# Loads paced by the value chunks' k tiles, and value chunks of 7, 5 and 4 heads, in a forgetting-attention layer

**Trace summary.** How to read it: one execution, slowest core, us unless ns; L and a number is a source line. 1 busy time by engine, 2 the same in 40 slices (tenths; PEclk the granted TensorE clock), 3 DMA queues, 4 the chain that set the end, 5 groups by cost and what they waited for, 6 DMA issues and landing times.

```text
span 286.6 us, 4309 instructions; the slowest of 8 cores (284.2 to 286.6 us)
## 1 busy us (share of the span) xinstructions
PE 280.5 (98%) x1668; PEld 246.6 (86%) x1668; DVE 143.9 (50%) x276; ACT 146.5 (51%) x225; POOL 124.8 (44%) x77
## 2 busy tenths in 40 slices
PE   7999999999999999999999999999999999999994
PEld 7999999999999988888787878878787878888684
DVE  1586337215830366482635455373536445656783
ACT  2575796124411385655624335374454537685471
POOL 3000002920300233507954564549598674989000
PEclk9999999999999999999999999999999999999999
DMA  7999994372046249782411605052182704658102
GB/s 157 295 321 319 312 313 148 89 262 75 2 120 256 75 128 267 274 240 99 136 50 38 220 3 183 1 171 88 38 291 98 231 6 174 201 209 287 49 1 74
DMA packets 17573, 45.14 MB, mean 158 GB/s; under 512 B 2288, under 2 KB 3712, under 8 KB 17552
## 3 DMA queue, kind: packets, MB, share of 16 engines
q1 hardware_dynamic: 16816, 44.32, 47.8%
q10 hardware_dynamic: 432, 0.53, 0.7%
q0 software_dynamic: 304, 0.02, 0.2%
HBM read 44.25 MB, written 0.60 MB: 157 GB/s over the span
## 4 chain that ended last, share of the span: by engine, by line
PE 95%; DMA 2%; DVE 1%; ACT 1%; issue 0%; DVEq 0%
PE ps L704 45%; PE ps L604 32%; PE ps L788 6%; PE ps L754 2%; PE ps L768 2%; PE ps L727 2%; PE ps L745 2%; DMA x_head<-g_and_x 2%; PE ps L774 1%; ACT v L969 0%; PE ps L809 0%; PE ps L796 0%; PE ps L733 0%; PE ps L661 0%; PE ps L803 0%; DVE lpcb L1177 0%
## 5 line engine op out<-in xcount | busy, mean ns | idle before, releaser
L704 PE MATMUL ps<-xh,wsp 128*128 128x512 f32 x224 | 80.4, 409 | 0.0
L704 PEld LDWEIGHTS ps<-xh,wsp 128*128 128x128 f32 x224 | 42.1, 188 | 10.5 <-issue 2.6
L704 PE MATMUL ps<-xl,wsp 128*128 128x512 f32 x112 | 43.9, 392 | 0.0
L604 PE MATMUL ps<-wsp,xh 128*128 128x336 f32 (+2 forms) x192 | 42.7, 327 | 0.7 <-ACT xh L844 0.7
L604 PEld LDWEIGHTS ps<-wsp,xh 128*128 128x128 f32 x192 | 33.4, 195 | 1.0 <-issue 1.0
L604 PE MATMUL ps<-wsp,xl 128*128 128x336 f32 (+2 forms) x96 | 27.4, 326 | 0.0
L587 POOL TENSOR_TENSOR vs<-v,vs 128x512 fp32r<-128x512 f32 x16 | 19.1, 1199 | 11.0 <-ACT vs L946 10.9
L704 PEld LDWEIGHTS ps<-xl,wsp 128*128 128x128 f32 x112 | 21.2, 189 | 2.7
L951 ACT ACTIVATE lpcb<-lpcb,nmax 128x512 f32<-128x512 f32 x16 | 11.2, 725 | 23.2 <-DVE nmax L1141 23.2
L1110 DVE TENSOR_TENSOR ps<-ps,rstd_b 128x512 f32<-128x512 f32 x14 | 9.7, 695 | 24.8 <-PE ps L704 24.8
L788 PEld LDWEIGHTS ps<-vs,pt 128*128 128x128 f32 (+7 forms) x256 | 20.4, 144 | 1.5 <-DVE pt L1151 0.5
(11 more groups left out here) (200 smaller groups left out, 607.5 us busy)
## 6 DMA issues: line engine op xcount, KB each, us to landing
wraw<-w_units SPq DMA_DIRECT2D x28, 512.0 KB, 5.9
lpcb<-w_units SPq DMA_DIRECT2D x13, 512.0 KB, 5.9
lpcb<-x_n SPq DMA_DIRECT2D x8, 512.0 KB, 11.1
lpcb<-scratch SPq DMA_DIRECT2D x8, 512.0 KB, 5.1
v<-x_t SPq DMA_DIRECT2D x5, 512.0 KB, 12.7
lpcb<-scratch SPq DMA_DIRECT2D x16, 128.0 KB, 3.2
wraw<-w_units SPq DMA_DIRECT2D x4, 384.0 KB, 6.8
wraw<-w_units SPq DMA_DIRECT2D x4, 320.0 KB, 9.7
```

The costliest lines, as they stand in the source:

```text
L604: return mm(ps[:, t, 0:w], (xh, xl)[S_HALF[e]][:, k, t * P:(t + 1) * P], w_cols(u, M_HALF[e], slice(k % 2 * w, (k % 2 + 1) * w)), start=(k ...
L704: i = mm(into, lhs, rhs, start=(first and e == 0 and kind != "G"), stop=(last and e == MMS - 1))
```

**Timings so far.**

| | before |
|---|---|
| measured time, median of 2 | 288.78 us |
| the profiled execution's own time | 288.35 us |
| span in the profile, slowest core (284.2 to 286.6 over the cores) | 286.6 us |
| TensorE busy | 280.5 us (98%) |
| VectorE, ScalarE, GpSimd busy | 143.9, 146.5, 124.8 us |
| chain that ended last | TensorE 95%, DMA 2%, VectorE 1%, ScalarE 1% |
| TensorE idle, longest waits | 1.1 us (constants at the start), 0.7 us (first x part) |
| granted TensorE clock | 0.997 to 1.000 on every core |

**Computes.**

```python
h = rmsnorm(x, ln_pre)
q, k, v, z, fl = split(h @ w_in)                 # w_in is 1024 x 4112, fl has 16 columns
cum = cumsum(log_sigmoid(fl + b_f), over tokens)
logits = q @ k.T * 64 ** -0.5 + cum[query] - cum[key]     # causal, by head
o = softmax(logits) @ v
y = (o * silu(z)) @ w_out
x = x + rmsnorm(y, ln_post)
x = x + (p @ ple_w_proj) * sigmoid(x @ ple_w_gate + ple_b_gate)
```

**Modification.** The value chunks become 7, 5 and 4 heads wide (464, 320 and 256 columns) where they were 5, 5 and 6 (336, 320 and 384). A new semaphore `v_tile` counts finished k tiles of the value stage, and SyncE waits for it (`reached(c, k)`) before it issues each of the loads of that stage. The token-major rows of x (`load_rows`, for the norm) go among them, one at a time. The split places of the units before K 1 rotate through eight places where they rotated through five. ScalarE and VectorE split seven Q units ahead of their drains of chunk 2 (`EARLY_Q`) where they split four. The load of xq_t and its scaling come later; the key units 2 and 3 and the late key units are asked for later. The sum of matmuls and what they compute stay.

```diff
--- before.py
+++ after.py
@@ -40,8 +40,8 @@
 M_HALF = (0, 1, 0)
 
 
-CHUNK_HEADS = (5, 5, 6)
-HEAD_AT = (0, 5, 10)
+CHUNK_HEADS = (7, 5, 4)
+HEAD_AT = (0, 7, 12)
 CHUNKS = len(CHUNK_HEADS)
 CHUNK_W = [n * HD + (HEADS if c == 0 else 0) for c, n in enumerate(CHUNK_HEADS)]
 
@@ -54,7 +54,7 @@
             for part in ((slice(0, HALF), slice(HALF, T)) if k in HALVED else (slice(0, T),))]
 STAGES = 4
 KK = KT // 2
-EARLY_END = 2 * KK - 1
+EARLY_END = KK + 2
 
 
 UNITS = ([("V", c, i) for c in range(CHUNKS) for i in range(KK)]
@@ -74,7 +74,7 @@
 
 FIRST_Q = UNIT["Q", 0, 0]
 
-SPLIT_AT = (["A", "B", "kt1", "pt", "vs"] * len(UNITS))[:FIRST_K]
+SPLIT_AT = (["A", "B", "kt1", "pt", "vs", "spare", "kt0", "qt"] * 3 + ["B", "A", "kt1", "pt", "spare"])
 FROM_K = {
     ("K", 1, 0): ("A", 2), ("K", 2, 0): ("B", 0), ("K", 3, 0): ("A", 1), ("K", 4, 0): ("B", "ends"), ("K", 5, 0): ("A", 0),
     ("E", 1, 0): ("xqt", 1), ("Y", 0, 0): ("spare", 2), ("K", 6, 0): ("B", "ends"), ("Y", 1, 0): ("v0", 0),
@@ -83,7 +83,8 @@
     ("G", 0, 1): ("x6", "ends"), ("G", 0, 2): ("x3", 2), ("G", 0, 3): ("x7", "rstd"), ("G", 1, 0): ("A", 0),
     ("G", 1, 1): ("kt0", "mids"), ("G", 1, 2): ("spare", 1), ("G", 1, 3): ("v4", "ends")}
 SPLIT_AT += [FROM_K[u][0] for u in UNITS[FIRST_K:]]
-RAW_AT = [u % 3 if u < FIRST_Q else (0, 1, 2, "lp", "cb")[(u - FIRST_Q) % 5] if u < FIRST_K else FROM_K[UNITS[u]][1]
+EARLY_Q = 7
+RAW_AT = [u % 3 if u < FIRST_Q + 6 else ("lp", "cb", 0, 1, 2)[(u - FIRST_Q - 6) % 5] if u < FIRST_K else FROM_K[UNITS[u]][1]
           for u in range(len(UNITS))]
 
 
@@ -147,7 +148,7 @@
 
 
 EXTRA = ([], [], [], [("E", 1, 0), ("Y", 0, 0)], [("Y", 1, 0), ("Y", 0, 1)], [("Y", 1, 1)])
-LOADS = ([("K", 5, 0)], [("E", 1, 0), ("Y", 0, 0)], [("K", 6, 0)], [("Y", 1, 0), ("Y", 0, 1)],
+LOADS = ([("K", 4, 0)], [("K", 5, 0), ("E", 1, 0)], [("Y", 0, 0), ("K", 6, 0)], [("Y", 1, 0), ("Y", 0, 1)],
          [("K", 7, 0), ("Y", 1, 1), ("Y", 0, 2), ("Y", 1, 2)], [("Y", 0, 3), ("Y", 1, 3)])
 
 
@@ -172,20 +173,21 @@
     def load(*units):
         out.extend(("load", UNIT[u]) for u in units)
 
-    split(*(("Q", 1, i) for i in range(KK)))
+    split(("Q", 1, 3), ("Z", 0, 0), ("Z", 0, 1))
     out += [("group", "Q", 0, k) for k in range(KT)] + [("q_drain", 0)]
-    split(*(("Z", 0, i) for i in range(KK)))
+    split(("Z", 0, 2), ("Z", 0, 3), ("K", 0, 0))
     out += [("group", "Q", 1, k) for k in range(KT)] + [("q_drain", 1)]
-    split(("K", 0, 0), *(("Z", 1, i) for i in range(KK)))
+    split(*(("Z", 1, i) for i in range(KK)))
     out += [("group", "Z", 0, k) for k in range(KT)] + [("q_turn",), ("q_split",), ("z_gate", 0)]
     fill(KT)
     split(("K", 1, 0))
-    load(UNITS[FIRST_K + 3])
     out += [("mask", 0)]
     fill(KT)
     out += [("group", "Z", 1, k) for k in range(KT)] + [("z_gate", 1)]
     out += [("v_split", 0), ("p_load",)]
+    load(("K", 2, 0))
     fill(LEAD)
+    load(("K", 3, 0))
     for pr in range(PAIRS - 1):
         h0, h1 = 2 * pr, 2 * pr + 1
         out += [("logits", pr), ("v_split", h1)]
...
@@ -438,6 +441,10 @@
 
             return w_in[RAW_AT[u]], 16 * sum(RAW_AT[w] == RAW_AT[u] for w in range(u + 1))
 
+        def tile_done(c, k):
+
+            return (v_tile, (KT - 1) * c + k + 1) if k < KT - 1 else (v_ready, (c + 1) * TT)
+
         def used(u):
 
             kind, n, i = UNITS[u]
@@ -447,8 +454,10 @@
                 return ple_ready, 2
             if kind != "E" and i == KK - 1:
                 return (v_ready, (n + 1) * TT) if kind == "V" else ({"Q": q_ready, "Z": z_ready, "Y": y_ready, "G": g_ready}[kind], n + 1)
+            if kind == "V":
+                return tile_done(n, 2 * i + 1)
             inner = [w for w in range(u + 1) if UNITS[w][0] == "E" and UNITS[w][1] < PK - 1
-                     or UNITS[w][0] not in "KE" and UNITS[w][2] < KK - 1]
+                     or UNITS[w][0] not in "KEV" and UNITS[w][2] < KK - 1]
             return w_used, len(inner)
 
         @block.sync
@@ -490,41 +499,78 @@
             sp.dma_start(w_raw(0)[:, FIRST_COLS], w_units[0, :, FIRST_COLS]).then_inc(w0_in, 16)
             sp.dma_start(v[:, 0, FIRST_PARTS[2]], x_t[0, :, FIRST_PARTS[2]]).then_inc(x0_in[2], 16)
             sp.dma_start(w_raw(0)[:, LATER_COLS], w_units[0, :, LATER_COLS]).then_inc(w_in[RAW_AT[0]], 16)
-            for i, (k, part) in enumerate(X_PIECES):
-                if i:
-                    sp.dma_start(v[:, k, part], x_t[k, :, part]).then_inc(x_in[i], 16)
-                if k in (1, 3) and part.stop == T:
-                    load_unit((k + 1) // 2)
+            def load_x(k):
+                for i, (k_, part) in enumerate(X_PIECES):
+                    if k_ == k and i:
+                        sp.dma_start(v[:, k, part], x_t[k, :, part]).then_inc(x_in[i], 16)
+
+            def reached(c, k):
+                sp.wait_ge(*tile_done(c, k))
+
+            load_x(1)
+            load_unit(1)
+            load_x(2)
+            reached(0, 0)
+            load_x(3)
+            reached(0, 1)
+            load_unit(2)
+            load_x(4)
+            reached(0, 2)
+            load_x(5)
+            load_rows(0)
+            reached(0, 3)
             load_unit(3)
+            load_x(6)
+            reached(0, 4)
+            load_x(7)
+            load_rows(1)
+            reached(0, 5)
             load_unit(4)
-            for t in range(STAGES):
-                load_rows(t)
-            for u in range(KK + 1, 2 * KK):
-                load_unit(u)
-            for t in range(STAGES, TT):
-                load_rows(t)
-            sp.dma_start(xq_first[:], xq).then_inc(xq_in, 16)
-            sp.dma_start(xq_raw[:].rearrange("p (k n) -> p k n", k=KT), xq_t).then_inc(xq_t_in, 16)
+            load_rows(2)
+            reached(0, 6)
+            load_unit(5)
+            load_rows(3)
+            reached(0, 7)
+            load_rows(4)
             sp.dma_start(bf[:], f_bias).then_inc(bf_in, 16)
             sp.dma_start(b_cols[:], b_gate).then_inc(b_in, 16)
-            for u in range(2 * KK, FIRST_Q):
-                load_unit(u)
-            sp.dma_start(mask_sb[:], mask).then_inc(mask_in, 16)
-            for u in range(FIRST_Q, FIRST_Q + 3):
-                load_unit(u)
+            reached(1, 0)
+            load_unit(6)
+            sp.dma_start(xq_first[:], xq).then_inc(xq_in, 16)
+            reached(1, 1)
+            load_rows(5)
+            reached(1, 2)
+            load_rows(6)
+            load_unit(7)
+            reached(1, 3)
+            load_rows(7)
+            reached(1, 4)
+            load_unit(8)
+            reached(1, 5)
+            load_unit(9)
             sp.wait_ge(rstd_turned, 1)
             for b in range(P // 32):
                 sp.dma_start(rstd_row[:, 32 * b:32 * b + 32], rstd_sq[32 * b:32 * b + TT, 1]).then_inc(rstd_out, 16)
             sp.wait_ge(rstd_out, 16 * (P // 32))
             sp.dma_start(rstd_b[:].rearrange("p (t n) -> p t n", t=TT),
                          rstd_row.rearrange("(o t) n -> o t n", o=1).to_broadcast([P, TT, P])).then_inc(rstd_in, 16)
+            reached(1, 7)
+            sp.dma_start(xq_raw[:].rearrange("p (k n) -> p k n", k=KT), xq_t).then_inc(xq_t_in, 16)
+            load_unit(10)
+            reached(2, 0)
+            sp.dma_start(mask_sb[:], mask).then_inc(mask_in, 16)
+            load_unit(11)
+            for u in range(FIRST_Q, FIRST_Q + 3):
+                reached(2, u - FIRST_Q + 1)
+                load_unit(u)
             sp.wait_ge(gate_dve, 6)
             sp.dma_start(scratch, gate_work[0]).then_inc(gates_out, 16)
             sp.wait_ge(gates_out, 16)
-            for u in range(FIRST_Q + 3, FIRST_K + 3):
-                if u == FIRST_K + 1:
-                    load_bias(0)
+            for u in range(FIRST_Q + 3, FIRST_K + 1):
+                if u < FIRST_Q + 7:
+                    reached(2, u - FIRST_Q + 1)
                 load_unit(u)
+            load_bias(0)
             for what, *a in ORDER:
                 if what == "bias":
                     load_bias(a[0])
...
@@ -642,8 +687,8 @@
                             m = v_product(c, k, t, e)
                         if k == KT - 1:
                             m.then_inc(v_ready, 1)
-                    if k % 2 and k < KT - 1:
-                        m.then_inc(w_used, 1)
+                    if k < KT - 1:
+                        m.then_inc(v_tile, 1)
 
 
             pe.wait_ge(const_set, 1)
@@ -816,11 +861,11 @@
             def split_hi(u):
                 act.wait_ge(*loaded(u))
                 before = prior(SPLIT_AT, u)
-                if before is not None:
-                    act.wait_ge(*used(before))
-                elif SPLIT_AT[u] == "kt0":
+                if SPLIT_AT[u] == "kt0" and u >= FIRST_K:
                     act.wait_ge(late_ready, PAIRS - 1)
                     act.wait_ge(early_ready, HEADS - 2)
+                elif before is not None:
+                    act.wait_ge(*used(before))
```

(65 more changed lines are left out.)

**Forecast.** TensorE was taken to set the time (95% of the chain of waits). 288.8 - 1.2 (start) + 0.5 (scaling) + 6.5 (stop behind chunk 2) + 0.5 (clock) = 295.1 us; 295.0 us was predicted, range 290.5 to 298.5.

**After the run.** New time over old: 1.0433, so slower.

The kernel after took 301.71 us (median of 11 runs, 300.34 to 303.64), beside 288.87 us (median of 10) for the one before on the same chips: 1.0433 times as long, interval 1.0399 to 1.0466. It is slower by 12.8 us by the medians and 12.5 by the ratio; 295.0 us was forecast, with a range up to 298.5.

What follows compares the result with a forecast made beforehand.

Steps and rivals of the forecast that it cites:

- one long stop of TensorE: Behind value chunk 2: TensorE stands 6.5 us for the last Q unit's load, its split, two ScalarE drains and hand-overs.
- the clock after that stop: After the stop behind chunk 2: 0.5 us allowed for TensorE's clock coming back, which no row showed.
- the load: Load of the last Q unit split ahead of the drain of chunk 2: say 4.5 us, quickest 3.8, median 5.9.
- The reason given for the late load: Last early Q unit's load waits for k tile 7 of chunk 2, so for the end of the chunk.
- VectorE's longer scaling of value columns: Seam of chunks 0 and 1: VectorE scales 3584 columns instead of 2560, 3.9 us instead of 2.82; 0.5 us counted.
- The matmuls cost the same in sum: Value chunks: 0.418 ns per column over a fixed 13 ns, so equal sums before and after; 120 ns at 256 columns.
- The start: First tiles of the value stage: wider first products and fewer loads in the way give back about 1.2 us.
- Nothing was recovered later: After the stop behind chunk 2: later work is TensorE bound and recovers nothing.

**Why the prediction was wrong.**

The way was right and the size was not: slower was forecast, 295.0 us with 298.5 at the most, and 301.71 us was measured against 288.87 us. The time was lost by one long stop of TensorE: behind value chunk 2 it stood 7.1 us, and at a lowered clock it lost 2.7 us more, 9.8 of the 12.4 us of the slowest core. Two steps of the prediction failed: it put 0.5 us for the clock after that stop, where 2.7 were measured, and it put nothing for ScalarE's wait behind chunk 0, which cost 2.0 us and 1.5 us of clock.

**The main cause, named correctly.** The change makes ScalarE split seven Q units before it drains value chunk 2, where it split four. From the start of chunk 2 (79.43 us) it is 28.2 us to the landing of the seventh unit (102.49 + 5.13 = 107.62), and the chunk now takes 23.05 us. TensorE stood 7.1 us (6.4 to 7.9 over the cores), for which 6.5 was said; the load took 5.13 us, for which 4.5 was said. With only the seven put back to four, the rest of the change kept, that stop vanished on all cores and the kernel took 294.5 us, 1.0212 times before in place of 1.0433. Waits of 1.0 to 2.9 us for later splits came in its place.

**The reason given for the late load was only the last of several.** The prediction laid it on one wait: the load of the seventh unit waits for the last k tile of chunk 2. It did, and was issued when the chunk ended. But with the waits of the last four Q loads dropped, the kernel still took 299.6 us and TensorE stood 6.0 to 7.8 us. In the changed kernel the fifth and sixth unit were also split after the end of the chunk (at 104.81 and 106.07 us, end 102.49). Behind the last wait stands a row of dependences. Value units 10 and 11 and the first three Q units are held for k tiles and issued 29 to 36 us later than before. ScalarE and GpSimd split units 10 and 11 only after ScalarE's part of the forget gates, which start when chunk 1 ends. The third Q unit can be loaded only then. VectorE stood 3.7 us for a copy of xq that ScalarE makes behind its split of that unit. Only then did VectorE split the second and third Q units, and so the raw place for the sixth came free at about 100.2 us. The new widths take 10.3 us off chunk 2, the very time in which this row must run. With the old widths, the last waits dropped and the wait behind chunk 0 repaired, the stop was 1.0 to 3.1 us, though the kernel still took 296.2 us. With the new widths and the loads from value unit 8 on freed, it was 3.6 to 5.2 us and the kernel took 298.8 us; there VectorE was held by the gates and xq themselves.

**The clock after the stop: 0.5 us allowed, 2.7 us measured.** The granted clock fell to 0.50 while TensorE stood, which is the 1.2 GHz level, and after the restart it read 0.52 in the stretch from 110 to 115 us with 13 matmuls where 23 fit. The first 72 Q matmuls took 19.04 us (18.4 to 19.1 over the cores) and not 16.36. By the Trainium skill, "TensorE: Matmul & The Clock Gate", Part 1, a hardware monitor halves TensorE's clock when it has been idle and restores it after steady work. The trace agrees: 0.50 in the stop, 1.00 from 115 us.

**A stop that was missed: behind chunk 0.** ScalarE now squares token-major tile 3 ahead of the drain of chunk 0, and its load (issued behind k tile 6, landed 4.84 us later) ends after the chunk. TensorE stood 2.0 us on the slowest core, 0.9 to 2.1 over all, and on the slowest core the clock fell after it for 1.5 us more. With that square moved behind the drain the stop was gone (0.2 us at most); the two times of that variant, 298.6 and 301.5 us, don't settle what it is worth. This is the same pattern as the large one, and the prediction didn't look for it at the other seam.

**What didn't come.** The prediction charged 0.5 us to VectorE's longer scaling of value columns at the seam of chunks 0 and 1. The two seams after chunks 0 and 1 show no wait of TensorE for VectorE in the changed kernel.

**What held.** The matmuls cost the same in sum: 120 ns at 256 columns, 23.05 us for chunk 2. The start gave back 1.1 us (1.2 said), as a remainder that no run isolates. Nothing was recovered later: 170.5 and 170.4 us from the end of the first 72 Q matmuls on.

**What the sum came to.** Said: -1.2 + 0.5 + 6.5 + 0.5 = +6.3. Measured on the slowest core: -1.1 + 2.0 + 1.5 + 7.1 + 2.7 + 0.2 = +12.4. The missing 6.1 us are the unseen stop with its clock (3.5), the clock after the large one (2.2) and the stop itself (0.6), less the 0.5 that didn't come, with 0.3 of small differences.

**Open.** With both stops repaired the kernel took 293.3 us, 1.0174 times before (1.0107 to 1.0241), with 0.8 to 3.1 us of waits for Q and Z splits on every core. With the held loads freed and value units 10 and 11 split earlier as well, those waits were gone on the four cores read (0.3 us on one), but a new stop of 1.4 to 3.2 us behind chunk 1 came with that edit, and the kernel took 293.7 us in one run. So the late loads and splits made those waits; which of the two, and whether undoing both without the new stop gives the time of before, stays open. The waits for k tiles in chunk 0 and the eight split places were in every variant, so their share is not measured.

**What to carry to other kernels.**

Work that an engine does ahead of a drain in its program order has to be in before the drain, and with it the loads it reads: for each seam, add up the time from the event that starts that row (here the end of chunk 1, which starts the gates) to the landing of the last unit, and hold it against the time of the stage. Shortening a stage shortens that time even when the matmul work in sum is the same. When a late load has several waits before it, dropping the last one shows little: follow the raw place, who frees it and what that engine does first. A stop of several us on TensorE can cost more than itself (7.1 us cost 9.8 here); count the matmuls of the next stretches, since the busy share stays full at half the clock.

**What the runs showed of the hardware.**

- The same short stop lowers the clock at one time and not at another. Behind chunk 0, 2.0 us of standing on core 4 were followed by a clock of 0.66 from 50 to 55 us and 29.93 us for the 192 matmuls; on core 0, 2.1 us of standing were followed by 1.00 and 28.40 us (the row below is core 0's, with 36 matmuls where core 4 had 26). With four Q units ahead, one core of four that stood 2.0 or 2.1 us fell (29.93 us again).

```profile
50.00:55.00 5.00, 5.00 (x36) 5.00 (x35) 0.00 (x0) 1.25 (x3) 1.10 (x2) 1.00 0.23 60
```

- GpSimd's subtraction of a 128x512 shape is slowed beside VectorE. In the kernel with the freed loads and seven Q units, timeline of core 3:

```profile
69.53 3.88 DVE L1075 TENSOR_TENSOR v<-v,col 128x3584 f32<-128x3584 f32 x1
70.05 5.78 POOL L590 TENSOR_TENSOR wsp<-wraw,wsp 128x512 fp32r<-128x512 f32 x2 [15.56 <-ACT wsp L865]
...
75.79 1.26 POOL L590 TENSOR_TENSOR kt_<-wraw,kt_ 128x512 fp32r<-128x512 f32 x1
```

  Two of them took 5.78 us; the first started while VectorE scaled 3584 value columns and took 4.51 us, to 1.1 us past VectorE's end, and the second took 1.29 us and the next 1.26. The wider first chunk makes that VectorE operation longer (3.88 us, 2.82 before). In the kernel before, a 128x768 subtraction beside the 2.82 us operation took 3.79 us and the next 1.85, on every core. By the Trainium skill, "GPSIMD Engine Reference", 8. Key points, GpSimd shares its SBUF interfaces with VectorE, and they contend when VectorE's instruction has two SBUF inputs, as here. The trace agrees.
- A load issued earlier doesn't land earlier by as much: the seventh Q load took 5.13 us when issued at 102.49, and 7.03 us when issued at 98.70 right behind the sixth.
